# Down matrices of experts 2 to 31 loaded through ScalarE's DMA queue, with an earlier fourth fill slot and shorter start and routing chains

## The diff under test

SyncE issues all runs of experts 0 and 1, and after that up and gate only. ScalarE issues the two down runs of expert j+1 right after it has copied the turned activation of expert j. The last down run (95) is no longer halved. The fourth area of the small slots waits for the end of the input projections only. The first weight piece is cast by VectorE and not by ScalarE. There are four warm matmuls at the start, two more behind the first transposes, and two in the routing. The first expert's tokens are scaled in two halves. The loops that were `Fori` over turns of four experts on ScalarE are now over three.

```diff
-HALVED = (RING, NE * EP - 3, NE * EP - 1)
+HALVED = (RING, NE * EP - 3)
-WARM = 5
+WARM, KEEP_WARM = 4, 2
...
-            def load_expert(e, c, wait):
+            def mine(e, r):
+                return r < 2 * RUNS or isinstance(e, int) and e < 2
+
+            def load_expert(e, c, wait, mine=mine):
                 for r in range(EP):
-                    if isinstance(e, int) and e * EP + r in HALVED:
+                    if isinstance(e, int) and e * EP + r in HALVED and mine(e, r):
                         load_halves(e, c, r, lambda h: wait(r, h))
+                    elif not mine(e, r):
+                        continue
...
                                 if area < RING1:
                                     slot_split(max(n for n in range(NP1) if n % RING1 == area) + RING1)
+                                elif area == RING1:
+                                    sp.wait_ge(blocks_done, 2 * NIN)
                                 else:
                                     sp.wait_ge(blocks_done, 2 * (NP1 - 1 if area < 14 else NP1))
...
             turn_normed(x_turned)
+            pe.wait_ge(kz_ready, 1)
+            for n in range(KEEP_WARM):
+                pe.matmul(bank(2), kz[:, 0, 0, 0:P], ..., start=True, stop=True)
...
-            for n in range(WARM):
+            for n in range(KEEP_WARM):
                 pe.matmul(bank(2), ident, cst[:, 0:512], start=True, stop=True)
             pe.wait_ge(M_ready, 1)
...
-                pe.wait_ge(xe_ready, j + 1)
+                if at(j, 0):
+                    pe.wait_ge(xe_half, 1)
+                else:
+                    pe.wait_ge(xe_ready, j + 1)
...
-            split_high(0, 0, 16, 0, fresh=True)
             act_e.wait_ge(par_ready, 1)
...
+            def load_down(e, c):
+                for r in range(2 * RUNS, EP):
+                    s = phys((c * EP + r) % RING)
+                    src = experts[2][bass.ds(e, 1), :, r % RUNS, :, :]
+                    act_e.dma_start(ring[:, s, :], src.rearrange("a p r n -> p (a r n)")).then_inc(slot_full[s], 16)
+
+            def turn(j, c, used, load=True):
+                copy_r(j + 1)
+                squash(j)
+                take_act(j)
+                if load:
+                    load_down(j + 1, c + 1)
+                take_y(used + (c + 1) * EP)
+
+            for c in range(UNROLL):
+                turn(c, c, 0, c > 0)
+            with act_e.Fori(1, NE // UNROLL) as it:
+                for c in range(UNROLL):
+                    turn(it * UNROLL + c, c, it * (UNROLL * EP))
+            for c in range(NE % UNROLL):
+                turn(NE - NE % UNROLL + c, c, (NE - NE % UNROLL) * EP, c + 1 < NE % UNROLL)
...
+            rest_of(NKV - 1)
             v.tensor_tensor(below, lg, ..., ALU.subtract).then_inc(shifted_ready, 1)
             steps.link(v.memset(top8[:, :, TOPK:8], MASKED))
-            rest_of(NKV - 1)
```

More of the change, by code:

```diff
@@ L257, in hybrid_block @@
         blocks_done = sem("blocks_done")
-        wH_ready = sem("wH_ready")
+        wH_ready, first_high = sem("wH_ready"), sem("first_high")
         wL0_ready, wL1_ready = sem("wL0_ready"), sem("wL1_ready")
@@ L278, in hybrid_block @@
                                                      sem("wT_ready"))
-        G_ready, Gw_ready, gathered, xe_ready = sem("G_ready"), sem("Gw_ready"), sem("gathered"), sem("xe_ready")
+        G_ready, Gw_ready, gathered, xe_ready, xe_half = (sem("G_ready"), sem("Gw_ready"), sem("gathered"),
+                                                            sem("xe_ready"), sem("xe_half"))
         gmin_ready, sig_ready, act_ready = sem("gmin_ready"), sem("sig_ready"), sem("act_ready")
@@ L426, in _ @@
                     e = sp.value_load(eid[0:1, bass.ds(j, 1)], min_val=0, max_val=NE - 1)
-                    load_expert(e, 0, lambda r, s: True)
+                    load_expert(e, 0, lambda r, s: True, lambda e, r: True)
             for t in range(TT):
@@ L497, in project_first @@
                         if k == 0:
-                            pe.wait_ge(wH_ready, m + 1)
+                            pe.wait_ge(first_high, m + 1)
                         for x in (low, high):
@@ L514, in _ @@
             turn_normed(x_turned)
+            pe.wait_ge(kz_ready, 1)
+            for n in range(KEEP_WARM):
+                pe.matmul(bank(2), kz[:, 0, 0, 0:P], kz[:, 0, :, :].rearrange("p h t -> p (h t)"), start=True, stop=True)
             pe.wait_ge(par_ready, 1)
@@ L652, in wide @@
                     halved = run is not None and run + r in HALVED
+                    if run == 0 and r == 1:
+                        pe.wait_ge(xe_ready, 1)
                     if halved:
@@ L807, in square_sums, with split_high @@
                                          accum_out=small[:, col + t:col + t + 1]).then_inc(ssq_ready, 1)
-            def split_high(n, s, uses, par, fresh=False):
+            def split_high(n, s, uses, par, fresh=False, rise=1):
                 act_e.wait_ge(piece_full[s], uses)
@@ L816, in split_high @@
                                    slot(s).rearrange("p (k n) -> p k n", k=KB)[:, :, m * P:(m + 1) * P],
-                                   ).then_inc(wH_ready, 1)
+                                   ).then_inc(wH_ready, rise if m == 0 else 1)
             def split_high_in_turn(i, c):
@@ L833, in _ @@
                                      scale=g1T[:, k:k + 1]).then_inc(hH_ready, 1)
-            split_high(1, 1, 16, 1, fresh=True)
+            act_e.wait_ge(first_high, 2)
+            split_high(1, 1, 16, 1, fresh=True, rise=3)
             split_high(2, 2, 16, 0)
@@ L1023, in split_low @@
             def split_low(n, par):
-                dve.wait_ge(wH_ready, n * 2 + 2)
+                if isinstance(n, int) and n == 0:
+                    dve.wait_ge(first_high, 2)
+                else:
+                    dve.wait_ge(wH_ready, n * 2 + 2)
                 s = (n if isinstance(n, int) else par[0]) % RING1
@@ L1046, in _ @@
             v.tensor_copy(parT[:, :], psum[:, 7, 0:92]).then_inc(par_ready, 1)
+            dve.wait_ge(piece_full[0], 16)
+            for m in range(2):
+                v.tensor_copy(wH[:, 0, m, :, :],
+                              slot(0).rearrange("p (k n) -> p k n", k=KB)[:, :, m * P:(m + 1) * P]).then_inc(first_high, 1)
             dve.wait_ge(par_ready, 1)
@@ L1278, in take_xe @@
                                 slot_r.unsqueeze(1).broadcast_to([P, KB, CW]), ALU.mult).then_inc(xe_ready, 1)
-            take_xe(0)
+            dve.wait_ge(gathered, 1)
+            dve.wait_ge(slot_r_ready, 1)
+            for half in range(2):
+                ks = slice(half * RUN, (half + 1) * RUN)
+                v.tensor_tensor(xe[:, ks, :], psum[:, 6, half * RUN * CW:(half + 1) * RUN * CW].rearrange("p (k c) -> p k c", k=RUN),
+                                slot_r.unsqueeze(1).broadcast_to([P, RUN, CW]), ALU.mult).then_inc((xe_half, xe_ready)[half], 1)
             steps.link(v.tensor_copy(cnt[:, :], psum[:, 7, 128:128 + NE]))
@@ L1375, in split_low @@
             def split_low(n, s, par):
-                pool.wait_ge(wH_ready, n * 2 + 1)
+                if isinstance(n, int) and n == 0:
+                    pool.wait_ge(first_high, 1)
+                else:
+                    pool.wait_ge(wH_ready, n * 2 + 1)
                 g.tensor_tensor(wL[:, par, 0, :, :], slot(s).rearrange("p (k n) -> p k n", k=KB)[:, :, 0:P],
```

## What the kernel has to compute

```python
x = x + merged @ w_out[layer]
h = rms_norm(x, g_ffn[layer])
logits = xt @ w_router + b_router
top_logit, top_idx = lax.top_k(logits, 4)
top_w = softmax(top_logit)
# for each expert e, on the tokens that chose it:
g = jnp.minimum(xblk @ w_gate[e] + b_gate[e], 7.0)
u = jnp.clip(xblk @ w_up[e] + b_up[e], -7.0, 7.0)
y = (g * sigmoid(1.702 * g) * (u + 1.0)) @ w_down[e] + b_down[e]
# y, weighted by top_w, is added to the token's row; then a last RMSNorm
```

## Where the time went without the edit

| what | value |
|---|---|
| time, median of 3 runs | 1202.0 us |
| the profiled execution: its time, its span | 1202.24 us, 1200.4 us |
| TensorE matmul busy | 1122.9 us (94%) |
| VectorE, ScalarE, GpSimd busy | 365.2, 236.6, 129.5 us |
| rate of the DMA engines, 11th slice of 40 to the last but one | 424 to 429 GB/s |
| chain that ended last, by engine | PE 61%, DMA 30%, DVE 6%, ACT 2% |
| TensorE's idle time in front of L663 (expert matmuls), of it ended by a transfer of w_up | 41.5 us, 20.6 us |
| up, gate, down runs of 2048 KB: from issue to landing, median | 37.1, 37.7, 38.6 us |
| one cast of a weight half by ScalarE (L815) | 1048 ns |

### Profiler output for the unedited kernel

The page is one execution under the profiler, slowest core; times in us unless marked ns, Lnnn a source line. Parts: engine busy times, 40 slices in busy tenths (PEclk is TensorE's granted clock), DMA queues, the critical chain, the costliest instruction groups (busy, mean ns, idle before and its releaser), DMA issues.

```text
span 1200.4 us, 18118 instructions
## 1 busy us (share of the span) xinstructions
PE 1122.9 (94%) x7456; PEld 575.1 (48%) x7456; DVE 365.2 (30%) x682; ACT 236.6 (20%) x410; POOL 129.5 (11%) x98
## 2 busy tenths in 40 slices
PE   8899999998999999999999999999998999999996
PEld 7899999983333333333333333333333333333332
DVE  5866885773111111122111111111111111111112
ACT  4556555351001100100010010001100110011001
POOL 4443444440000000000000000000000000000000
PEclk9999999999999999999999999999999999999999
DMA  9544556779999999999999999999999999999994
GB/s 334 169 141 152 168 183 211 239 310 410 428 427 427 427 428 428 428 428 429 429 429 429 429 427 427 427 429 427 427 428 429 429 428 429 429 429 428 429 424 203
DMA packets 71690, 448.06 MB, mean 373 GB/s; under 512 B 5481, under 2 KB 45765, under 8 KB 46693
## 3 DMA queue, kind: packets, MB, share of 16 engines
q1 hardware_dynamic: 71184, 446.75, 90.5%
q10 hardware_dynamic: 469, 0.77, 0.2%
HBM read 446.06 MB, written 1.05 MB: 372 GB/s over the span
## 4 chain that ended last, share of the span: by engine, by line
PE 61%; DMA 30%; DVE 6%; ACT 2%; issue 1%; POOL 0%; ACTq 0%; DVEq 0%; POOLq 0%
PE psum L663 35%; DMA ring<-in_w_gate 27%; PE psum L450 10%; PE psum L454 5%; DMA ring<-in_w_up 3%; PE psum L633 2%; PE psum L467 2%; PE psum L689 1%; DVE work L1265 1%; DVE work L1260 1%; DVE work L1262 1%; ACT work L958 1%; PE psum L648 1%; PE psum L641 1%; PE psum L510 1%
## 5 line engine op out<-in xcount | busy, mean ns | idle before, releaser
L663 PE MATMUL psum<-ring,work 128*64 128x512 f32 x3072 | 686.7, 596 | 41.5 <-DMA ring<-in_w_up 20.6
L663 PEld LDWEIGHTS psum<-ring,work 128*64 128x64 f32 x3072 | 212.6, 137 | 463.7 <-issue 372.2
L1258 DVE TENSOR_SCALAR work<-psum 128x512 f32<-128x512 f32 x32 | 22.1, 692 | 415.8 <-PE psum L663 415.8
L1378 POOL TENSOR_TENSOR w<-ring,w 128x1024 fp32r<-128x1024 f32 x38 | 102.1, 2693 | 107.9 <-ACT w L815 107.9
L1260 DVE TENSOR_SCALAR work<-psum 128x512 f32<-128x512 f32 x32 | 22.1, 692 | 281.6 <-PE psum L663 281.6
L1416 POOL COPY chosen<-pick 96x64 bf16 (+1 forms) x32 | 7.5, 233 | 875.9 <-PE psum L689 875.9
L450 PE MATMUL psum<-hL,w 128*128 128x256 f32 x384 | 95.5, 286 | 1.7 <-ACT w L815 1.1
L450 PE MATMUL psum<-hH,w 128*128 128x256 f32 x384 | 94.2, 283 | 0.0
L1028 DVE TENSOR_TENSOR w<-ring,w 128x1024 fp32r<-128x1024 f32 x38 | 78.2, 2063 | 40.1 <-ACT w L815 40.1
L815 ACT CAST w<-ring 128x1024 fp32r<-128x1024 f32 x76 | 76.3, 1048 | 32.8 <-PE psum L454 21.9
L450 PEld LDWEIGHTS psum<-hL,w 128*128 128x128 f32 x384 | 73.7, 192 | 4.8 <-issue 2.6
(11 more groups left out here) (198 smaller groups left out, 858.5 us busy)
## 6 DMA issues: line engine op xcount, KB each, us to landing
ring<-in_w_up SPq DMA_DIRECT2D x64, 2048.0 KB, 37.1
ring<-in_w_down SPq DMA_DIRECT2D x63, 2048.0 KB, 38.6
ring<-in_w_gate SPq DMA_DIRECT2D x62, 2048.0 KB, 37.7
ring<-in_w_in SPq DMA_DIRECT2D x26, 1024.0 KB, 5.1
ring<-in_w_conv_o SPq DMA_DIRECT2D x4, 1024.0 KB, 5.0
ring<-in_w_attn_o SPq DMA_DIRECT2D x4, 1024.0 KB, 6.0
ring<-in_w_out SPq DMA_DIRECT2D x4, 1024.0 KB, 6.6
ring<-in_w_gate SPq DMA_DIRECT2D x4, 1024.0 KB, 25.7
```

What stands on the lines that cost most here:

```text
L663: mm = pe.matmul(psum[64 * h:64 * h + 64, b, :], src[:, k, :], w[:, k2, h * 512:(h + 1) * 512], start=(bias_of is None and k == 0), stop=( ...
L1258: v.tensor_scalar(uc, psum[:, 4, :], LIMIT, -LIMIT, ALU.min, ALU.max)
L1378: g.tensor_tensor(wL[:, par, 0, :, :], slot(s).rearrange("p (k n) -> p k n", k=KB)[:, :, 0:P], wH[:, par, 0, :, :].bitcast(F32), ALU.subtr ...
```

## Timing with the edit

Run time went up by 0.71%.

The changed kernel takes 1209.96 us (median, 1209.46 to 1211.21), the kernel before 1201.72 us: the ratio is 1.0071, 95% interval 1.0058 to 1.0083, so it is slower by about 8.2 us. The profiled execution took 1210.16 us, its span is 1208.3 us (before: 1202.24 and 1200.4).

What follows compares the result with a forecast made beforehand. From about 260 us to near the end, transfers at some 428 GB/s were taken to bound the kernel. Start -4.5 us and end +7 us sum to +2.5 us, about 1204 us, range 1196.5 to 1209.

Steps and rivals of the forecast that it cites:

- the sign: Whole kernel: slower, by +2.5 us; chances 0.48 slower by over 0.2%, 0.2 within 0.2%, 0.32 faster by over 0.2%.
- The failed step: Inside the transfer stream: unequal sharing between the queues costs nothing, since SyncE always has runs outstanding.
- The gain of the start: Before 260 us: an earlier fourth area fills idle DMA time, TensorE follows 2 to 3 us earlier; 4.5 us gained.
- the hole before 260 us: Two stretches before 260 us, DMA engines 6.4 us idle; one run of 4.9 us was to go in.
- The work behind the stream: Last expert: gate lands last, leaving 12.6 us of work after the stream where about 5 us stood; 7 us more.

## Afterwards

### Why the prediction had the sign right and the size wrong

The forecast was +2.5 us (1204 us), the measurement +8.2 us. The main cause of the measured slowdown is the move of the down matrices to a queue that is served beside SyncE's. It costs 11.8 us beside the other changes: with all down runs issued by SyncE again and the rest of the change kept, the kernel took 0.9973 of the kernel before, against 1.0071 with the move. The 11.8 us are two things: about 9 us because TensorE ends later behind the stream, and about 2.8 us because the DMA engines run dry where ScalarE takes over.

**The failed step: "Inside the stream the unequal sharing costs nothing, as SyncE always has runs outstanding."** The forecast put this term at nothing, and so let the kernel keep a gain of 4.5 us. At the hand-over SyncE did not always have runs outstanding. Before, it issued expert 2's down runs at 310.5 us, as slots of expert 1's up and gate came free. ScalarE issues them only behind expert 1's turned activation, at 319.8 us. TensorE does not wait for transfers yet at that time, so few runs are outstanding: the last gate run issued, at 304 us, landed 11.0 us later, and SyncE's next run waits for expert 1's gate matmuls, over at 316.7 us. The DMA share fell to 0.88 and 0.38 in the two stretches of 6 us from 308 us: 4.4 us idle in that execution. With the hand-over moved one expert later the gap was 2.3 us. Of two kernels with the last five experts' down runs back in order, the one in which ScalarE begins with expert 2 still had the gap and took 0.9995 of the kernel before; the one in which it begins with expert 6 had none and took 0.9972, 2.8 us less and as fast as with one queue. So in the middle of the stream the sentence is right: there the two queues cost nothing in time, although TensorE waits for gate.

**The gain of the start, 4.5 us forecast: about 3.3 us, and hardly any of it kept.** The earlier fourth area does fill the hole before 260 us, from 6.4 us idle down to 2.9, and TensorE starts the experts 3.0 us earlier, at the upper end of the 2 to 3 us forecast. With all down runs on SyncE this was worth 3.3 us; its trace has a new gap of 1.1 us from 296 to 302 us, and that this is what is missing from the 4.5 us is likely, not shown. In the changed kernel the gap of 4.4 us followed, and the stream ended only about 0.5 us earlier than before, where the forecast had it 4.5 us earlier. How the 3.3 us divide between fill, first projection and routing was not tried.

**The work behind the stream, 7 us more forecast: 8 us; the size near, the mechanism right in part.** The prediction said that down would take half the rate from the last expert's up and gate, that gate's bytes would land last, and that 12.6 us of work would then follow the stream, where 5 us did before. It rounded 12.6 - 5 = 7.6 us down to 7. The last gate run landed at 1184.02 us and the last down matmul ended at 1196.90 us, 12.9 us later. Before, it ended at 1189.72 us, about 5 us behind the stream's end. In the Trainium skill, DMA: Bandwidth & Descriptors, section "Queues, rings and completion order", each DMA engine takes turns between the queues it has work for, packet by packet. The trace agrees in that both queues are served at once, with a median of 17.7 us to landing for down against 33.0 us for the gate runs that were issued before it.

The prediction told this as an event of the last expert, and that picture was too small. With the last expert's two down runs alone put back in order, the kernel was still at 1.0071. TensorE waits for late gate runs all along the stream, 16 times in the changed kernel, and carries the delay along. An expert is 6 x 2.097 MB at 428 GB/s = 29.4 us of transfers, and 27.15 us of TensorE's cycle where it waits for none, so it regains only about 2.2 us per expert, and 8 us need more than three. With the last five experts' down runs put back, the kernel took 0.9995 of the kernel before, 9 us less than with the last expert's alone, and down ended at 1189.60 us.

The sum that the runs give: -3.3 us (start, fill, routing) + 2.8 us (hand-over) + 9 us (behind the stream) = +8.5 us, against 8.2 us measured. Each term is known to 1.5 to 2.5 us, so part of that agreement is luck. The traces of the two kernels say the same: the stream ends 0.5 us earlier, down ends 7.2 us later, and the whole span is 7.9 us longer. Of the 5.7 us that the forecast lacked, the gain that was not kept is about 4, and the work behind the stream about 1; the rest is within what single executions differ by.

### What to carry to other kernels

Where a stream of transfers set the time, a second queue added no rate and took away the order: what was issued later, and needed later, overtook what was needed now. Before such a move, look at three places and not at the middle: the hand-over, where a later issue point may leave the engines without work (here the gap shrank from 4.4 to 2.3 us one expert later, about the 2.2 us by which TensorE runs ahead of the stream per expert); the end, where whatever lands last has the rest of the computation behind it; and how much slack per step the compute engine has to make up a delay, since that says how many steps must be in order again. And a gain early in such a stream is kept only as far as nothing behind it lets the engines run dry.

### What the runs showed of the hardware

Two queues moved the same bytes in the same time: from 400 to 1100 us the DMA share was 1.01 and the rate 428 GB/s in the kernel before and in the changed one alike. In the Trainium skill, DMA: Bandwidth & Descriptors, section "Issuing engines are not separate DMA queues", transfers of all issuing engines run on the same 16 DMA engines and interleave; the trace agrees, with 428 GB/s for one queue and for two.

A late gate run can cost TensorE more than the wait. In one expert of the changed kernel it stood idle for 2.5 us until 1066.5 us, and then ran 3 us at a granted clock of 0.50, which is 1.2 of 2.4 GHz, so that a run's 16 matmuls took 5.22 us where they take 3.68 us elsewhere:

```profile
1063.00:1066.50 3.50, 0.98 (x6) 0.10 (x2) 0.00 (x0) 0.00 (x0) 0.00 (x0) 0.97 0.99 421
1066.50:1069.50 3.00, 2.98 (x8) 0.99 (x10) 0.00 (x0) 0.00 (x0) 0.00 (x0) 0.50 1.01 431
```

The engines' share was 0.99 and 1.01 there, so the stream went on as fast as ever, and TensorE waited for a gate run again later, at 1125.24 us; nothing shows that the slower matmuls lengthened the kernel. That later wait, of 2.7 us, was followed by 16 matmuls in 3.68 us at a granted clock of 1.00, so a wait of this length does not always bring the lower clock.
